# Moving the value products and modulation tiles ahead of the transposes of probabilities

## What was changed

In all three attention stages the loop over the units is reordered on TensorE alone: the scores of unit a, then the values of unit a-2 and the modulation tile, and last the transposes of unit a-1. In the first attention `mod_cols` moves into `values`, between its wait for `o_out` and its wait for the copies. The programs of the other engines stay as they were.

```diff
--- before.py
+++ after.py
@@ -882,12 +882,12 @@
                 for a in range(n + 2):
                     if a < n:
                         scores(a)
-                    if 1 <= a <= n:
-                        probs_T(a - 1)
                     if a >= 2:
                         values(a - 2)
                     if a in MOD_IN[l]:
                         mod_tile(MOD_IN[l][a])
+                    if 1 <= a <= n:
+                        probs_T(a - 1)
 
             def attend_ab():
 
@@ -914,12 +914,14 @@
                             ins = pe.transpose(PS[:, 4 + c, j * P:(j + 1) * P], PR[:, a % 2, c, j * P:(j + 1) * P], ident[:, :])
                     ins.then_inc(sem("pT_done"), 1)
 
-                def values(q):
+                def values(q, mod):
                     u = units[2 * q]
+                    if q:
+                        pe.wait_ge(sem("o_out"), 2 * q)
+                    if mod is not None:
+                        mod_cols(mod)
                     pe.wait_ge(sem("pt_dve"), 2 * q + 2)
                     pe.wait_ge(sem("pt_act"), 2 * q + 2)
-                    if q:
-                        pe.wait_ge(sem("o_out"), 2 * q)
                     for j in range(u.nk // P):
                         for c in range(2):
                             ins = pe.matmul(PS[64 * c:64 * c + 64, 6, 0:256], lhsT=u.v[c][:, j, :],
@@ -929,14 +931,13 @@
                 for a in range(n + 2):
                     if a < n:
                         scores(a)
+
+                    if a >= 3 and a % 2:
+                        values((a - 3) // 2, MOD_IN[0].get(a - 1))
+                    if a in MOD_IN[0]:
+                        mod_tile(MOD_IN[0][a])
                     if 1 <= a <= n:
                         probs_T(a - 1)
-                    if a - 1 in MOD_IN[0]:
-                        mod_cols(MOD_IN[0][a - 1])
-                    if a >= 3 and a % 2:
-                        values((a - 3) // 2)
-                    if a in MOD_IN[0]:
-                        mod_tile(MOD_IN[0][a])
 
             def row_bcast():
```

## What the kernel has to compute

```python
mod = jax.nn.silu(c) @ w_mod[l] + b_mod[l]              # 1024 x 6144 weights per layer
# layer 0 (window attention with sinks, full attention; 256 latent and 256 context tokens)
p = jax.nn.softmax(q @ k.T * scale); o = p @ v           # 8 + 8 heads of 64
# layer 1 (differential attention, 8 heads, 2 components each)
a = p[:, :, 0] - lam * p[:, :, 1]; o = a @ v
# block 2 (causal-by-chunk attention, 8 heads of 96, values of 64; beside it a convolution)
p = softmax(q @ k.T * scale + mask); o = p @ v
...
y = (silu(xb @ w1[e]) * (xb @ w3[e])) @ w2[e]            # 32 experts
```

## The kernel as it stood

| | before |
|---|---|
| median of three (lowest to highest) | 2227.05 us (2226.55 to 2231.69) |
| profiled execution: its own time, its span | 2227.65 us, 2225.9 us |
| mean granted TensorE clock | 0.945 |
| TensorE busy, VectorE busy, ScalarE busy | 1911.0, 718.5, 389.8 us |
| 134 to 288 us (first attention and its surroundings): TensorE, VectorE, ScalarE | 121.54, 94.49, 78.84 us of 154.00 |
| 1053 to 1154 us (second attention): the same | 75.58, 64.83, 42.12 us of 101.00 |
| 1780 to 1866 us (third attention and what is ahead of it): the same | 68.71, 60.76, 24.34 us of 86.00 |

### Its profile

One profiled execution on the slowest core, in us unless ns is written; L12 is line 12 of the kernel. 1 busy time (PEld: TensorE's weight loads), 2 busy tenths in 40 slices (PEclk: granted clock), 3 DMA queues, 4 the chain that ended last, 5 costly groups with the idle time before them and its releaser, 6 DMA issues.

```text
span 2225.9 us, 30307 instructions
## 1 busy us (share of the span) xinstructions
PE 1911.0 (86%) x11975; PEld 1134.9 (51%) x11975; DVE 718.5 (32%) x1814; ACT 389.8 (18%) x865; POOL 20.5 (1%) x39
## 2 busy tenths in 40 slices
PE   6978887999999995799967998888884976899995
PEld 3434444666666653344534655444552754466652
DVE  2766546211111112760655111101113375422111
ACT  2125521000000001211421000000002122111111
POOL 0000000000000001000000000000000000000000
PEclk9989997999999998899988999999997998899997
DMA  9526604799999996812835999999995445479993
GB/s 295 213 76 221 196 0 152 302 429 426 426 427 427 427 426 257 302 61 72 323 151 191 395 428 425 428 428 426 428 426 211 156 143 235 162 297 423 423 423 139
DMA packets 134559, 656.32 MB, mean 295 GB/s; under 512 B 17624, under 2 KB 23231, under 8 KB 88926
## 3 DMA queue, kind: packets, MB, share of 16 engines
q1 hardware_dynamic: 114848, 621.42, 69.4%
q10 hardware_dynamic: 17342, 25.65, 3.3%
q0 software_dynamic: 2304, 8.39, 1.1%
HBM read 629.22 MB, written 26.21 MB: 294 GB/s over the span
## 4 chain that ended last, share of the span: by engine, by line
PE 56%; DMA 27%; DVE 11%; ACT 3%; issue 2%; SPq 0%; ACTq 0%; POOL 0%; DVEq 0%; POOLq 0%
DMA ring<-in_w_dram 22%; PE PS L1053 10%; PE PS L819 8%; PE PS L1094 6%; PE PS L1029 6%; PE PS L997 5%; PE PS L1061 4%; DMA ring<-in_w_up_e_dram 3%; PE PS L738 2%; PE PS L1100 2%; PE PS L1192 1%; PE PS L948 1%; PE PS L925 1%; PE PS L753 1%; PE PS L878 1%
## 5 line engine op out<-in xcount | busy, mean ns | idle before, releaser
L1053 PE MATMUL PS<-ring,WK 128*64 128x256 f32 x3968 | 448.6, 381 | 37.8 <-DMA ring<-in_w_dram 35.0
L1053 PEld LDWEIGHTS PS<-ring,WK 128*64 128x64 f32 x3968 | 276.7, 137 | 192.8 <-DMA ring<-in_w_dram 52.6
L2101 DVE TENSOR_TENSOR WK<-PS,WK 128x256 f32<-128x256 f32 x80 | 34.0, 425 | 804.6 <-PE PS L1053 657.9
L1029 PE MATMUL PS<-WK,QT 128*128 128x128 f32 x2048 | 248.1, 282 | 8.3 <-DVE WK L2064 8.3
L1029 PEld LDWEIGHTS PS<-WK,QT 128*128 128x128 f32 x2048 | 238.9, 196 | 26.1 <-issue 17.3
L1094 PE MATMUL PS<-ring,WK 128*64 128x512 f32 x1008 | 229.2, 596 | 25.5 <-DMA ring<-in_w_dram 23.6
L1294 ACT ACTIVATE V<-PS 128x512 f32<-128x512 f32 (+3 forms) x120 | 76.7, 639 | 847.9 <-PE PS L1094 640.9
L819 PE MATMUL PS<-ring,HT 128*128 128x512 f32 x512 | 223.7, 592 | 0.0
L819 PEld LDWEIGHTS PS<-ring,HT 128*128 128x128 f32 x512 | 95.4, 190 | 111.0 <-issue 111.0
L1094 PEld LDWEIGHTS PS<-ring,WK 128*64 128x64 f32 x1008 | 70.9, 137 | 143.3 <-issue 134.6
L2090 DVE COPY WK<-PS 128x1024 f32<-128x1024 f32 x48 | 58.8, 1225 | 197.5 <-PE PS L1029 197.5
(11 more groups left out here) (304 smaller groups left out, 1737.7 us busy)
## 6 DMA issues: line engine op xcount, KB each, us to landing
ring<-in_w_dram SPq DMA_DIRECT2D x187, 2048.0 KB, 24.0
ring<-in_w_mod_dram SPq DMA_DIRECT2D x24, 2048.0 KB, 8.2
ring<-in_w_gate_e_dram SPq DMA_DIRECT2D x30, 1024.0 KB, 14.3
ring<-in_w_up_e_dram SPq DMA_DIRECT2D x30, 1024.0 KB, 16.9
ring<-in_w_down_e_dram SPq DMA_DIRECT2D x15, 2048.0 KB, 19.4
ring<-in_w_ada_dram SPq DMA_DIRECT2D x12, 2048.0 KB, 9.4
ybuf<-V ACTq DMA_DIRECT2D x128, 128.0 KB, 7.6
ring<-in_w_in_c_dram SPq DMA_DIRECT2D x6, 2048.0 KB, 19.2
```

The costliest lines, as they stand in the source:

```text
L1029: ins = pe.matmul(PS[:, B_T + k // 4, (k % 4) * P:(k % 4) * P + P], lhsT=Q4[:, t, k * P:(k + 1) * P], rhs=PICK[:, t, :], start=(t == 0), s ...
L1053: ins = pe.matmul(PS[64 * h:64 * h + 64, B_H1 + g, 0:256], lhsT=XT[:, k, 64 * par:64 * par + 64], rhs=wv[:, k, 256 * h:256 * h + 256], sta ...
```

## On the chip

The edit cost 0.67% of the run time.

The changed kernel took 2245.57 us (median of seven, 2239.70 to 2250.31) and the kernel before 2231.69 us (median of seven, 2226.55 to 2233.45) beside it: a ratio of 1.0067 with a 95% interval of 1.0053 to 1.0081, slower by 13.9 us between the medians and by 15 by the ratio. The profiled execution took 2242.64 us; its span is 2240.8 us.

A forecast was written before the change was run, and what follows sets the result against it. The prediction took TensorE's own gapless stream to set the pace in second and third attention iterations with a modulation tile. Losses of 4.4 and 5.4 us, with first attention net 0, added 9.8 to 2227: about 2237 us, range 2229 to 2245.

The forecast's parts named there:

- the three terms of the sum: Forecast changes of the attention stages: first net 0, second +4.4 us, third +5.4 us, together +9.8 us.
- the starting point: The time of the kernel before to which the forecast added its 9.8 us: 2227 us.
- The second attention was forecast to lose 4.4 us: Second attention: ScalarE's transposes and two copies take 2.0 us, TensorE arrives after 1.6; 0.4 us in 11 iterations, +4.4.
- The third attention was forecast to lose 0.9 us in each of 6 iterations: Third attention: VectorE copies values out after 2.3 us, TensorE arrives after 1.4; 0.9 us in 6 iterations, +5.4.
- The first attention was forecast to come out even: First attention: waits for normalised probabilities can shrink, but VectorE's and ScalarE's serial chain stays; gains and losses net 0.
- a loss of 0.6 for each long unmasked pair: First attention: VectorE's later transposes copy and mod_cols' wait cost about 0.6 us in each of four long unmasked pairs.
- the strongest way to the other side: First attention's 21.9 us of waits close by half and outweigh the other stages' losses: about 2226 us; no separate chance.
- The loss was forecast to stay to the end: Stages around attention start when it ends, with the ring of weights already filled, so the 9.8 us loss remains.

## Looking back

### Why the prediction was wrong: the third attention costs 21 us, not 5, and the first gains 12

The kernel became slower by 14 us (2245.57 against 2231.69, ratio 1.0067, interval 1.0053 to 1.0081), where 10 were forecast and 2237 us named, with a range to 2245. The direction was right. Two of the three terms of the sum were wrong, by 15 and by 12 us, and they nearly cancel: that the sum came within 4 us of the stages' +14.1 is luck. Of the 9 us between the named and the measured time the other 4.6 are the starting point, 2227.05 us then and 2231.69 beside the changed kernel. The main cause of the slowdown is the third attention: in it TensorE waits about a microsecond in each iteration for VectorE to copy out the values, and because of these gaps its clock falls to 1.2 GHz for much of the stage, which takes 75.10 us in place of 54.17.

- **The second attention was forecast to lose 4.4 us, 0.4 in each of 11 iterations, by ScalarE's copy of the transposes that stands ahead of its copy of the modulation tile.** The trace shows 5.73 us for an iteration in place of 5.28, and 105.49 us for the stage in place of 100.21: +5.3. The forecast size holds, its mechanism for about half of it: TensorE's waits for the copy of the tile are 2.7 us in 12 places. With the tile copied first and all else kept they went, and the iteration fell to 5.49 us, not to 5.28; the other 0.2 us of each, 2.2 in all, come with the order itself, which the forecast had at nothing. The stage fell further, to 100.97, as products at its end ran on a faster clock in that trace. By the Trainium skill, "PSUM — Partial Sum Buffer", section "Engine vs sequencer instructions", the queues of ScalarE and VectorE are strictly first in, first out. This trace agrees: the tile was ready at about 1091.7 us, when TensorE went on from it to the transposes, and its copy began at 1092.83, behind that of the transposes, for which ScalarE had been idle 1.75 us.

- **The third attention was forecast to lose 0.9 us in each of 6 iterations, as TensorE waits for VectorE to copy out the values.** The wait is there, 8.7 us in 7 places, and an iteration at the full clock is 6.3 us in place of 5.1: 1.2 us where 0.9 were forecast. The step that failed is that the sum took the durations of all other work as they were before. Over the stage the granted clock fell from 0.88 to 0.73, single modulation tiles took 3.64 us in place of 1.92, the same 320 products were busy 58.39 us in place of 44.70, and the stage grew by 20.9 us. Three runs show the cause. The new order in this stage alone cost 19.0 us. With the whole change, but VectorE copying out the values ahead of the transposes, so that that wait went, 18.6 us came back. And with VectorE as late as before but the wait filled with products that nothing reads, the cost fell from 19.0 to 8.6 us, with the clock at 0.88. So of this order's cost alone about 9 us are the waits and about 10 the clock that they bring down (by the ratios, 1.0103 and 1.0036, the clock's part is 15 us; by the stage in the two traces, 71.72 and 63.10, it is 8.6). Before, TensorE did not wait in this stage's repeating iterations, and the clock was 0.97 from 1822 to 1858 us.

  The Trainium skill, "TensorE: Matmul & The Clock Gate", section "A second HAM failure mode: psum-queue depth-cycling", tells of a kernel in which TensorE is briefly idle between groups of matmuls so often that its clock swings between its two levels. This trace agrees: no gap ahead of the columns of the modulation is over 1.9 us, five of the seven are 0.85 to 1.03, and with them filled or gone the clock was back. In the second attention gaps of 0.21 us in each iteration left the clock at 1.00 from 1060 to 1120 us.

- **The first attention was forecast to come out even: a gain of 0.4 us for each pair of units that is masked or has short keys, a loss of 0.6 for each long unmasked pair, nothing elsewhere.** It gained 12.1 us, and 12.1 also when it was reordered alone (2219.51 against 2231.63; 10.5 by the ratio, 0.9953). Short pairs gained 0.4 (6.94 to 6.51 us), as forecast; two masked ones gained 0.65 and 0.54 (10.45 to 9.80 and to 9.91). The step that failed is the long unmasked pairs: they gained 0.6 (9.52 to 8.88) in place of losing it, and no row stood behind that loss. And behind the last tile, where nothing was forecast, a pair of short units goes from 5.36 to 4.89 us.

  The waits give the sum. The 21.9 us in which TensorE waited for normalised probabilities became 6.8; new waits, for the copies of the modulation tile (2.5) and of the transposes (2.3), took back 4.8. That is 10.3 us net. About 2 us more are the clock: the same 800 products were busy 118.62 us before and 116.49 after. The forecast had named this as the strongest way to the other side: the 21.9 us closing by half. They closed by more than that, but the third attention lost more than this gave. Why they closed is read from the traces and shown by no run: the values and the tile now stand between the scores and the transposes and cover the time of the exponential, and VectorE's maximum waits 3.7 us for scores in place of 28.4. What the values and the tile give each is open.

- **The loss was forecast to stay to the end.** It does, and so does the gain: the stages sum to +14.1 us of the +14.9 in the span, and the first attention, 12.1 us shorter in the trace of the whole change, brings the kernel 12.1 us when it is reordered alone.

### What to carry to other kernels

Before moving an instruction on one engine, write down which copies of the other engines stand behind it in their queues, and for whom they are the last thing waited for; if TensorE sets the pace of a stage, a new wait there is a loss in full, and moving an instruction or two on the other engine may undo it. Price a repeated wait of TensorE of about a microsecond twice: once for itself, and once for the work around it at a slower clock; in the third attention the one was about 9 us and the other about 10. Where an order helps one stage and hurts another, take it for the first alone: that kernel took 2219.51 us, 0.9953 of the kernel before. That order together with a changed order on the other engines in the other two stages was not run.

### What the runs showed of the hardware that was not expected

Adding work made a stage faster. With the third attention alone in the new order, eighteen products of 256 columns in TensorE's gaps took that stage from 71.72 to 63.10 us, and its granted clock from 0.76 to 0.88.

The clock also varies where the order doesn't. In the two kernels that reorder the third attention alone, without and with the added products, the second attention stands in the old order; it took 100.19 us in the profiled execution of the one and 104.10 in that of the other. In their first 15 us the granted clock was 0.89 and 0.70; the columns are stretch, length, busy us (and instructions) of TensorE, its weight loads, VectorE, ScalarE and GpSimd, granted clock, DMA share, GB/s.

```profile
1054.65:1070.00 15.35, 10.00 (x52) 4.47 (x53) 9.39 (x20) 7.06 (x16) 0.00 (x0) 0.89 0.42 140
```

```profile
1054.65:1070.00 15.35, 9.99 (x40) 5.03 (x44) 8.97 (x19) 6.47 (x15) 0.00 (x0) 0.70 0.41 137
```

So a difference of 4 us between single traces of one stage can be the clock's alone, and a small change of a stage is better read from its iterations and its waits.
